# First norm of a two-layer token trunk: shift rows on TensorE, scale blocks on VectorE, modulation applied by ScalarE, loads reordered

## The diff under test

All 8 shift blocks are now made by TensorE: the two vectors are the stationary operand (`c_col`, 2 columns) and 512 columns of weights stream past them, 8 matmuls for each of two groups of four blocks. ScalarE copies the resulting two rows to SBUF (`p_row`), and four small matmuls against the identity turn them into columns, to which VectorE adds the bias (`shift_add`). VectorE makes only the 8 scale blocks, one for each tile. VectorE multiplies the tile by the broadcast reciprocal root in one instruction; ScalarE applies scale and shift twice, once rounded into `u_hi` and once in float32 back into `u32`, and VectorE subtracts the two. The loads are reordered: the first quarter of the shift weights comes ahead of `x`, the constants and the broadcast vectors come after `x`. TensorE does the second group of rows after the first norm's statistics and starts its first tile after that group's bias is added.

```diff
@@ -55,10 +55,7 @@
 V_ROWS = V_C + 2 * KT
 
 
-ADA_PE = 2
-ADA_SEQ = [(0, KT), (0, KT + 1)]
-for _kt in range(2, KT):
-    ADA_SEQ += [(0, KT + _kt), (0, _kt)]
+ADA_SEQ = [(0, KT + kt) for kt in range(KT)]
 ADA_FIRST = len(ADA_SEQ)
 ADA_SEQ += [(0, b) for b in range(2 * KT, ADA_BLKS)] + [(1, b) for b in range(ADA_BLKS)]
 ADA_N = len(ADA_SEQ)
@@ -214,8 +211,9 @@
 
 
         c_b = raw[:, 3, :].rearrange("p (s n) -> p s n", s=2)
-        p_unit = ar(a_v, UNIT).rearrange("p (b k n) -> p b k n", b=ADA_PE, k=KT)
-        t_unit = [ar(a, UNIT) for a in (a_q, a_f0, a_f1, a_qp, a_ks, a_a)] + [raw[:, 2, :]]
+        p_unit = [ar(a, 2 * UNIT) for a in (a_q, a_qp)]
+        p_row = arena[0:2, a_sg + D:a_sg + 2 * D].rearrange("p (b n) -> p b n", b=2)
+        t_unit = [ar(a, UNIT) for a in (a_f1, a_a, a_v)] + [raw[:, 2, :]]
 
         def ada_buf(n):
 
@@ -291,7 +289,8 @@
 
         vec_in, const_in, mask_in, c_in = sem("vec_in"), sem("const_in"), sem("mask_in"), sem("c_in")
         x_in = [sem(f"x_in{i}") for i in range(2)]
-        ada_p_in = sem("ada_p_in")
+        ada_p_in = [sem(f"ada_p_in{i}") for i in range(4)]
+        row_mm, row_ev = sem("row_mm"), sem("row_ev")
         ada_t_in = [sem(f"ada_t_in{i}") for i in range(ADA_FIRST // 2)]
         ada_in = [sem(f"ada_in{i}") for i in range(6)]
         shift_mm, shift_ready = sem("shift_mm"), sem("shift_ready")
@@ -396,8 +395,6 @@
         @block.sync
         def _(sp):
             sp.dma_start(vec[:], vecs).then_inc(vec_in, 16)
-            sp.dma_start(c_b.rearrange("p s n -> p (s n)"), cb_in).then_inc(c_in, 16)
-            sp.dma_start(cst[:], cf32).then_inc(const_in, 16)
 
             def slot_free(u):
 
@@ -418,17 +415,25 @@
             def load_x(b):
                 sp.dma_start(h[:, 4 * b:4 * b + 4, :], xt[:, 4 * b:4 * b + 4, :]).then_inc(x_in[b], 16)
 
+            def load_p(q):
+                sp.dma_start(p_unit[q // 2][:, q % 2 * UNIT:(q % 2 + 1) * UNIT],
+                             ada_p[:, q * UNIT:(q + 1) * UNIT]).then_inc(ada_p_in[q], 16)
+
+            load_p(0)
             load_x(0)
-            sp.dma_start(p_unit.rearrange("p b k n -> p (b k n)"), ada_p).then_inc(ada_p_in, 16)
+            load_p(1)
             load_x(1)
+            sp.dma_start(cst[:], cf32).then_inc(const_in, 16)
+            sp.dma_start(c_b.rearrange("p s n -> p (s n)"), cb_in).then_inc(c_in, 16)
             load_t(0)
             load(0)
+            load_p(2)
+            load_p(3)
             load_t(1)
+            load(1)
             load_t(2)
-            load(1)
-            for k in range(3, ADA_FIRST // 2):
-                load_t(k)
             load(2)
+            load_t(3)
             load(3)
             sp.dma_start(msk_in, masks).then_inc(mask_in, 16)
             for u in range(4, U0["moe"]):
@@ -575,11 +580,25 @@
             nc.scalar.activation(lbt[:, 0:2, :], lbt[:, 0:2, :], ACT.Exp).then_inc(e_ready, 1)
             nc.scalar.activation(c_col[:], vec[:, V_C:V_C + 2 * KT].rearrange("p (s k) -> p k s", s=2),
                                  ACT.Silu).then_inc(silu_ready, 1)
+            for kt in range(KT):
+                square(0, 0, kt)
+            act.wait_ge(row_mm, 1)
+            nc.scalar.activation(p_row[:, 0, :], B[0][0:2, :], ACT.Copy).then_inc(row_ev, 1)
             act.wait_ge(c_in, 16)
             for s_ in range(2):
                 nc.scalar.activation(c_b[:, s_, :], c_b[:, s_, :], ACT.Silu).then_inc(silu_ready, 1)
-            for kt in range(KT):
-                square(0, 0, kt)
+
+            def affine(kt):
+
+                act.wait_ge(gain_ready, kt + 1)
+                if kt % 4 == 0:
+                    act.wait_ge(shift_ready, kt // 4 + 1)
+                act.wait_ge(hn_ready, kt + 1)
+                for dst in (u_hi[:, kt], u32[:, kt % 4]):
+                    for s_, a, b in ((0, 0, CTX), (1, CTX, NTOK)):
+                        ins = nc.scalar.activation(dst[:, a:b], u32[:, kt % 4, a:b], ACT.Identity,
+                                                   scale=gain[:, 0, 0, kt, s_:s_ + 1], bias=mod[:, 0, kt, s_:s_ + 1])
+                ins.then_inc(uh_ready, 1)
 
             def first():
 
@@ -588,9 +607,10 @@
                 act.wait_ge(bcast_mm, 1)
                 nc.scalar.activation(rs_b, B[6][:], ACT.Copy).then_inc(rs_ready, 1)
                 for kt in range(KT):
-                    if kt < ADA_PE:
-                        act.wait_ge(shift_ready, 1)
-                    mod_hi(0, 0, 0, kt)
+                    if kt == 1:
+                        act.wait_ge(row_mm, 2)
+                        nc.scalar.activation(p_row[:, 1, :], B[1][0:2, :], ACT.Copy).then_inc(row_ev, 1)
+                    affine(kt)
                     his(1)
                 his(2)
                 for hh in range(HEADS):
@@ -928,24 +948,31 @@
                     dve.wait_ge(sq_ready, kt + 1)
                     tt(sq_sum, sq[:, 0] if kt == 1 else sq_sum, sq[:, kt % 2], ALU.add).then_inc(sq_used, 2 if kt == 1 else 1)
                     dve.wait_ge(sq_used, kt + 1)
+                dve.wait_ge(const_in, 16)
+
+                def shift_add(g):
+                    dve.wait_ge(shift_mm, g + 1)
+                    tt(mod[:, 0, 4 * g:4 * g + 4, :], B[2 + g][:, 0:8].rearrange("p (b s) -> p b s", s=2),
+                       bc(vec[:, V_BADA + 4 * g:V_BADA + 4 * g + 4], 2), ALU.add).then_inc(shift_ready, 1)
+
+                shift_add(0)
+                stats(0, 0)
                 dve.wait_ge(silu_ready, 3)
                 ada(1)
-                dve.wait_ge(const_in, 16)
-                stats(0, 0)
-                ada(1)
-                dve.wait_ge(shift_mm, 1)
-                tt(mod[:, 0, 0:ADA_PE, :], B[7][:, 0:2 * ADA_PE].rearrange("p (b s) -> p b s", s=2),
-                   bc(vec[:, V_BADA:V_BADA + ADA_PE], 2), ALU.add).then_inc(shift_ready, 1)
-                dve.wait_ge(shift_ready, 1)
                 dve.wait_ge(rs_ready, 1)
                 for kt in range(KT):
                     gain_of(0, 0, kt, kt + 1)
                     dve.wait_ge(x_in[kt // 4], 16)
-                    mod_scaled(0, 0, 0, kt, rs_b)
-                    if kt + 2 < KT:
-                        ada(2)
-                    mod_lo(0, 0, 0, kt)
+                    if kt >= 4:
+                        dve.wait_ge(u_ready, kt - 3)
+                    tt(u32[:, kt % 4], h[:, kt], rs_b, ALU.mult).then_inc(hn_ready, 1)
+                    if kt == 1:
+                        shift_add(1)
+                    if kt + 1 < KT:
+                        ada(1)
                     los(1)
+                    dve.wait_ge(uh_ready, kt + 1)
+                    tt(u_lo[:, kt], u32[:, kt % 4], u_hi[:, kt].bitcast(f32), ALU.subtract).then_inc(u_ready, 1)
                 for n_ in (2, 1):
                     ada(n_)
                     los(1)
@@ -1270,6 +1297,7 @@
                     i = n - ADA_FIRST
                     if n == ADA_FIRST:
                         pool.wait_ge(mean_sq, 1)
+                        pool.wait_ge(shift_ready, 2)
                     if n == ADA_WO:
                         pool.wait_ge(diff_mm[0], HEADS)
                     pool.wait_ge(ada_done, max(ADA_FIRST, ADA_FREE[i]))
@@ -1378,7 +1406,6 @@
 
 
             pe.wait_ge(ones_ready, 4)
-            pe.wait_ge(const_in, 16)
             pe.wait_ge(silu_ready, 1)
 
             def take_sub():
@@ -1451,16 +1478,30 @@
                     for _ in range(4):
                         proj_block(c0)
                 else:
-                    pe.wait_ge(ada_p_in, 16)
-                    for b in range(ADA_PE):
+                    def shift_rows(g):
                         for kt in range(KT):
-                            ins = mm(B[7][:, 2 * b:2 * b + 2], p_unit[:, b, kt, :], c_col[:, kt, :],
+                            if kt % 4 == 0:
+                                pe.wait_ge(ada_p_in[2 * g + kt // 4], 16)
+                            ins = mm(B[g][0:2, :], c_col[:, kt, :], p_unit[g][:, kt * 512:(kt + 1) * 512],
                                      start=(kt == 0), stop=(kt == KT - 1))
-                    ins.then_inc(shift_mm, 1)
+                        ins.then_inc(row_mm, 1)
+
+                    def shift_cols(g):
+                        pe.wait_ge(row_ev, g + 1)
+                        for b in range(4):
+                            ins = mm(B[2 + g][:, 2 * b:2 * b + 2], p_row[:, g, b * 128:(b + 1) * 128], ident[0:2, 0:2],
+                                     start=True, stop=True)
+                        ins.then_inc(shift_mm, 1)
+
+                    shift_rows(0)
+                    pe.wait_ge(const_in, 16)
+                    shift_cols(0)
                     stats(0, 0)
                     spread(0, 0)
+                    shift_rows(1)
+                    shift_cols(1)
                     pe.wait_ge(rs_ready, 1)
-                    pe.wait_ge(shift_ready, 1)
+                    pe.wait_ge(shift_ready, 2)
```

(2 more changed lines are left out.)

## What the kernel has to compute

```python
mod_l = (silu(c) @ w_ada[l] + b_ada[l]).reshape(B, 6, 1, D)      # vectors for the latent tokens
mod_c = (silu(c_ctx) @ w_ada[l] + b_ada[l]).reshape(6, 1, 1, D)  # and for the context tokens
u_lat = rms_norm(h_lat, norm_w[l, 0]) * (1 + mod_l[:, 1]) + mod_l[:, 0]   # scale is part 1, shift is part 0
u_ctx = rms_norm(h_ctx, norm_w[l, 0]) * (1 + mod_c[1]) + mod_c[0]
z = concatenate([u_ctx, u_lat]) @ w_in[l]                        # 1024 -> 3072 columns
# then a gated linear recurrence and a pooling group on z, output projection,
# a SwiGLU feed-forward (layer 0) or top-2-of-8 expert SwiGLU (layer 1), final norm
```

## Where the time went without the edit

| what | value |
|---|---|
| median of 3 runs | 1955.29 us (1954.01 to 1959.0) |
| profiled execution, its span | 1955.67 us, 1953.9 us |
| TensorE, VectorE, ScalarE busy | 94%, 80%, 55% of the span |
| 0 to 11.8 us: TensorE, VectorE busy | 0.0, 3.0 us |
| 11.8 to 32 us: TensorE, VectorE busy | 12.4, 14.9 us |
| 32 to 80 us: TensorE, VectorE, ScalarE busy | 39.0, 45.8, 12.1 us of 48 |
| 80 to 97 us: TensorE, VectorE, ScalarE busy | 15.3, 16.9, 9.7 us of 17 |
| a 128x512 float32 product on VectorE | 0.69 us |
| a 128x1024 `w_lo` on VectorE | 1.22 us |
| a 128x256 Identity or a 128x1024 `w_hi` on ScalarE | 0.50 us, 1.06 us |
| DMA from 12 to 32 us | 418 to 430 GB/s |
| landing of `x` tiles 0 to 3 and 4 to 7 | 9.2 us, 14.2 us |

### Its profile

One profiled execution on the slowest core, in us unless ns is written; L12 is line 12 of the kernel. 1 busy time (PEld: TensorE's weight loads), 2 busy tenths in 40 slices (PEclk: granted clock), 3 DMA queues, 4 the chain that ended last, 5 costly groups with the idle time before them and its releaser, 6 DMA issues.

```text
span 1953.9 us, 25627 instructions
## 1 busy us (share of the span) xinstructions
PE 1846.2 (94%) x8932; PEld 1542.8 (79%) x8932; DVE 1561.2 (80%) x1884; ACT 1079.1 (55%) x1252; POOL 96.5 (5%) x133
## 2 busy tenths in 40 slices
PE   5899988899999989998999999999999999999997
PEld 4688877788887878897788787887878878788775
DVE  7985778767677746566699898998989989899896
ACT  3312132322223233224587888878888788887875
POOL 0000002000000010001000000000000000000100
PEclk9999999899999999999799999999999999999998
DMA  7421233355554423126499999999999999999993
GB/s 307 171 97 67 91 140 119 111 191 196 202 185 172 157 81 108 65 78 252 163 386 365 368 374 355 386 363 371 370 359 385 363 369 375 357 381 368 382 383 135
DMA packets 76384, 495.55 MB, mean 254 GB/s; under 512 B 8608, under 2 KB 8864, under 8 KB 22688
## 3 DMA queue, kind: packets, MB, share of 16 engines
q1 hardware_dynamic: 61488, 439.65, 58.5%
q0 software_dynamic: 14832, 55.06, 8.0%
HBM read 486.80 MB, written 7.86 MB: 253 GB/s over the span
## 4 chain that ended last, share of the span: by engine, by line
PE 83%; DVE 8%; issue 3%; ACT 3%; DMA 1%; POOL 1%; ACTq 0%; DVEq 0%; SPq 0%; POOLq 0%
PE bank L1356 19%; PE bank L1358 19%; PE bank L1357 18%; PE bank L1767 5%; PE bank L1770 5%; PE bank L1768 5%; PE bank L1498 4%; DVE w_lo L799 1%; DVE spill L881 1%; PE bank L1728 1%; ACT w_hi L542 1%; DVE arena L808 1%; DVE arena L881 1%; DVE w_lo L808 1%; PE bank L1364 1%
## 5 line engine op out<-in xcount | busy, mean ns | idle before, releaser
L808 DVE TENSOR_TENSOR w_lo<-raw,w_hi 128x1024 fp32r<-128x1024 f32 x452 | 547.5, 1232 | 74.3 <-ACT w_hi L542 57.2
L542 ACT ACTIVATE w_hi<-raw 128x1024 fp32r<-128x1024 f32 x452 | 473.2, 1062 | 99.3 <-PE bank L1358 77.0
L1356 PE MATMUL bank<-w_hi,u_hi 128*128 128x512 f32 x1008 | 403.2, 400 | 12.1 <-DVE w_lo L808 8.9
L1358 PE MATMUL bank<-w_hi,u_lo 128*128 128x512 f32 x1008 | 394.0, 391 | 0.0
L1357 PE MATMUL bank<-w_lo,u_hi 128*128 128x512 f32 x1008 | 393.1, 390 | 0.0
L1356 PE MATMUL bank<-u_hi,w_hi 128*128 128x512 f32 (+1 forms) x912 | 349.4, 383 | 28.1 <-DVE w_lo L799 15.4
L1357 PE MATMUL bank<-u_lo,w_hi 128*128 128x512 f32 (+1 forms) x912 | 344.9, 378 | 0.0
L1358 PE MATMUL bank<-u_hi,w_lo 128*128 128x512 f32 (+1 forms) x912 | 344.5, 378 | 0.0
L808 DVE TENSOR_TENSOR w_lo<-arena,w_hi 128x1024 fp32r<-128x1024 f32 x224 | 271.5, 1222 | 11.8
L542 ACT ACTIVATE w_hi<-arena 128x1024 fp32r<-128x1024 f32 x224 | 236.1, 1061 | 54.7 <-PE bank L1770 54.7
L529 ACT ACTIVATE w_hi<-raw 128x1024 fp32r<-128x1024 f32 x130 | 136.2, 1055 | 198.0 <-PE bank L1358 176.4
(11 more groups left out here) (182 smaller groups left out, 1705.4 us busy)
## 6 DMA issues: line engine op xcount, KB each, us to landing
raw<-in_ms SPq DMA_DIRECT2D x226, 1024.0 KB, 7.1
arena<-in_ms SPq DMA_DIRECT2D x112, 1024.0 KB, 7.1
raw<-in_ws SPq DMA_DIRECT2D x68, 1024.0 KB, 4.9
raw<-in_ada_t POOLq DMA_DIRECT2D x72, 512.0 KB, 3.8
arena<-in_ada_t SPq DMA_DIRECT2D x6, 1024.0 KB, 20.8
arena<-in_ada_t POOLq DMA_DIRECT2D x8, 512.0 KB, 6.4
h<-in_xt SPq DMA_DIRECT2D x2, 1024.0 KB, 9.0
y_rows<-arena POOLq DMA_DIRECT2D x4, 512.0 KB, 8.2
```

The source lines that it names most:

```text
L542: nc.scalar.activation(w_hi[:, (S0["moe"] + s) % NS, :], half_of(m_slot(n % NRM), s % 2, 0), ACT.Copy).then_inc(hi_done, 1)
L808: return nc.vector.tensor_tensor(out, a, b, op)
L1356: mm(out, lh, rh, start=start, stop=False)
L1358: return mm(out, ll, rh, start=False, stop=stop)
```

## Expected

VectorE was taken to bound the kernel where the change acts, at 7.74 us a tile; tiles ending at 80 us instead of 86.4 and an earlier weight load gain 10 us, giving 1945.5 us, range 1941.5 to 1951.5.

## On the chip

Faster: a run takes 0.61% less time than it did.

The changed kernel takes 1944.98 us (median of 8 runs, 1939.4 to 1948.96), the kernel before 1956.75 us in its 8 runs (1951.56 to 1959.0). The ratio is 0.9939 with a 95% interval of 0.9923 to 0.9954, so the gain is 9 to 15 us and 0.6% in the middle. The time lies inside the range of 1941.5 to 1951.5 us. The profiled execution took 1948.82 us, one of the slower ones of the 8, with a span of 1947.0 us and a mean granted clock of 0.970, as low as in any of the 8.

A forecast was written before the change was run, and what follows sets the result against it.

The forecast's parts named there:

- VectorE bounds the kernel before, and TensorE takes over: First norm's tiles: VectorE's step falls from 7.74 us to about 5.5, so TensorE sets the pace at 5.5.
- The price ahead of the first tile: Second group of shift rows costs 8 to 9 us, then 2; first tile starts at 36 us instead of 34.4.
- The end of the tiles: First norm: eight tiles at 5.5 us each end at 80 us instead of 86.4.
- The wait behind the tiles: Last tile to scan: weight load issued some 9 us sooner, scan starts near 87.5 us instead of 97.49.
- Nothing behind gives it back: Behind the scan's start: the 10 us gained stay, since the chain there is TensorE and VectorE work of same kind.
- The rival: Ahead of first tile: float32 rows stay at 2 us each, time about 1956 us; chance of within 0.3% 0.18.

## Afterwards

### Why the prediction came out right, and which of its steps missed

**The main cause.** The kernel is 11.8 us faster by the medians (1956.75 to 1944.98 us, ratio 0.9939) because VectorE makes 8 modulation blocks instead of 14 in the first norm, so that TensorE no longer waits for it at each tile. VectorE's step from tile to tile fell from 7.74 to 4.95 us, under the 5.46 us of TensorE's 24 matmuls, and the scan behind the tiles (the first step of the recurrence) starts at 85.9 us instead of 97.5. Two runs show it from both sides. With six blocks' worth of reductions put back on VectorE and all else of the change kept, the step was 7.36 us, the scan started at 98.6 us and the kernel took 1962.0 us, which is 6.5 us above the kernel before (the last section has the reason as far as it is known). With only the six blocks left out of the kernel before, and nothing else changed, the step was 5.39 us, the scan started at 84.0 us and the kernel took 1941.8 us.

**VectorE bounds the kernel before, and TensorE takes over.** That was the prediction's ground, and it held. The step was put at 5.5 us and measured 4.95: the durations were added up from separate rows, but an instruction on VectorE starts some 0.08 us before the one ahead of it has ended, and the next start is 0.19 us behind the gain's and not 0.4. The error had no effect, as TensorE sets the pace either way.

**The price ahead of the first tile.** TensorE makes the shift in two groups of streamed rows, four blocks each. The first group was to hide under the loads, and the second to cost 8 to 9 us and then 2 us for copy, transposition and bias, with the first tile at 36 us. Measured: 8.19 us, 0.59, 1.06 and 0.2, and the first tile at 36.1 us. The broadcast was to end near 25 us, as in the kernel before or up to 1 us sooner; it ended at 25.9, against 25.6 before. The price was read from a matmul after idle, which took 2.1 us in two instructions, and from the rate at which other matmuls speed up: the two instructions of a 512-column float32 matmul began 0.43 us apart at the full rate and 0.85 us at the half. Leaving the second group out moved the scan by only about 2.4 us of its own, because the first tile then waits for VectorE and begins at the half rate.

**The end of the tiles.** The prediction put it at 86.4 us before and 80 after. After it was 79.7 us; before it was 89.4, so this step missed by 3 us: TensorE began the sixth tile at 72.9 us and did the last three one after another at 5.5 us each, well behind VectorE, which had done its part of the tiles at 80.9 us. The gain up to there was thus 9.7 us and not 6.4.

**The wait behind the tiles.** From the last tile to the scan, 11.1 us (86.4 to 97.5) were to become 7.5 (80 to 87.5), by an earlier load of weights: 3.6 us gained. The load was issued 14 us sooner (66.9 against 80.9 us), not 9, but took 8.7 us to land instead of 5.4. TensorE's wait between the last tile and the token-major piece fell from 1.4 to 0.4 us, and with the wait before the scan the stretch went from 8.1 to 6.2 us, 1.9 us gained. These two terms miss in opposite directions: 6.4 + 3.6 was forecast and 9.7 + 1.9 measured, so the sum (10 against 11.6 us at the scan) came out close in part by luck.

**Nothing behind gives it back.** In the medians this held: 11.6 us at the scan, 11.8 us at the end. In the single profiled execution it did not: the lead was 6.9 us at the end, and the section on the hardware shows where it went. Its TensorE had a mean granted clock of 0.970, against 0.975 in the profiled execution of the kernel before. The forecast named no such term. Single executions of the changed kernel differ by up to 9.6 us, about as much as the whole gain.

**The rival.** The time was to be about 1956 us if the rows had stayed at the slow rate of 2 us a matmul. At that rate they took 1.7 us a matmul, and only for the first few: of the first group, the first five of 16 instructions began 0.85 us apart and the later ones 0.43, 9.3 us in all.

**The parts that were not weighed.** The order of the loads brings the scan 4.4 us sooner (with the old order the scan started at 90.3 us and the kernel took 1944.0 us, which the timed runs as they stand don't tell from the changed kernel). Scale and shift on ScalarE bring 2.2 us at the scan, or 4.0 counted from the first tile; with them back on VectorE the step was 5.33 us, still under TensorE's, but the load behind the tiles and the sigmoids came late, and the kernel took 1948.3 us.

### What to carry to other kernels

Where one engine's step sets the pace of a pipeline, compare it with the next engine's step for the same tile: the gain of taking work away ends there, here at 5.46 us a tile. Work of a matrix times two vectors goes to TensorE cheaply when the vectors stay and the weights stream, 8.2 us for 512 columns by 1024 here. That is 2.05 us for a block of 128 outputs, where VectorE spends 2.4. It was never set against the form with the weights stationary at one clock: that took 6.96 us for two blocks at the half rate throughout. The work can also fill time in which TensorE would be idle and then start at the half rate. Follow the lead from mark to mark through both traces, and compare the granted clocks, before a difference of a few us at the end is explained by the change.

### What the runs showed of the hardware

**The lead changes later, with TensorE's clock.** Starts of the same matmuls in each profiled execution, as differences to the kernel before in us (by the matmuls' own starts, up to 0.1 us from the chain's), and last the ratio of the timed runs in us:

| kernel | scan of layer 0 | scan of layer 1 | last broadcast | by the ratio of timed runs |
|---|---|---|---|---|
| changed | -11.7 | -7.1 | -6.9 | -11.9 |
| six blocks' reductions put back on VectorE | +1.1 | +5.9 | +6.2 | +6.5 |
| loads in the old order | -7.3 | -9.7 | -9.7 | -9.4 |
| VectorE applies scale and shift | -9.6 | -8.1 | -8.1 | -6.6 |
| without the second group of rows | -16.4 | -16.6 | -17.1 | -12.7 |
| kernel before with six blocks left out | -13.6 | -15.5 | -16.2 | -14.3 |

TensorE's instructions behind the scan of layer 0 are the same in all of them, yet from there on the kernels lose up to 5.1 us on the kernel before or gain up to 2.6. The largest single loss of the changed kernel's profiled execution comes right behind the scan. Its chain of waits there, against the kernel before's at the same work:

```profile
90.41 4.59 PE bank L1539 x32
94.99 0.53 PE bank L1384
95.53 0.43 PE bank L1385
95.95 0.43 PE bank L1386
```

```profile
102.12 3.79 PE bank L1498 x32
105.90 0.29 PE bank L1356
106.19 0.23 PE bank L1357
106.42 0.23 PE bank L1358
```

The granted clock is 0.57 from 92 to 100 us in the changed kernel, and the lead falls from 11.7 to 8.5 us. It is back at 11.8 us where the kernel before has reached 225 us. Another such stretch is the norm of layer 1. Windows of the kernel before and of the changed one, shifted by the lead (stretch, its length, busy us and instructions of TensorE, weight loads, VectorE, ScalarE and GpSimd, granted clock, DMA share, GB/s):

```profile
726.00:732.00 6.00, 2.21 (x5) 1.16 (x6) 5.95 (x14) 5.08 (x10) 0.00 (x0) 0.61 0.50 175
732.00:740.00 8.00, 8.00 (x32) 6.51 (x31) 8.00 (x22) 5.31 (x11) 0.00 (x0) 0.87 0.01 4
```

```profile
716.70:722.70 6.00, 2.07 (x2) 0.50 (x2) 5.03 (x11) 4.83 (x9) 0.00 (x0) 0.50 0.48 169
722.70:730.70 8.00, 7.69 (x23) 6.17 (x24) 8.00 (x22) 4.69 (x11) 0.00 (x0) 0.66 0.02 6
```

TensorE idles there between statistics and first tile in both, but the granted clock is back at the full level sooner in the one (0.87 against 0.66 of it over the second stretch), and between the statistics and the scan of layer 1 the changed kernel's lead falls from 9.7 to 7.1 us. The Trainium skill, "TensorE: Matmul & The Clock Gate", section "What's actually happening", says that the throttled state is the default and activity releases it, with the levels of 1.2 and 2.4 GHz. The spacings of 0.43 and 0.23 us for 512 columns agree with two levels. Which stretch is caught at the half rate differs between executions and kernels.

**The time of a single execution goes with its mean granted clock.** The changed kernel took 1948.96 us at 0.970 and 1939.4 at 0.977, the kernel before 1960.33 at 0.972 and 1951.12 at 0.979. Over 62 executions of all these kernels, the distance of an execution's time from its kernel's mean and the same distance of its clock have a correlation of -0.92, and 0.01 of the clock goes with 11.7 us. With this slope, an estimate of each kernel at one clock of 0.975, against the kernel before (1956.3 and 1956.4 us in its two sets of runs):

| kernel | mean clock of its runs | mean time, us | at 0.975, estimate | against the kernel before |
|---|---|---|---|---|
| before, two sets | 0.9761, 0.9751 | 1955.0, 1956.2 | 1956.3, 1956.4 | |
| changed | 0.9736 | 1944.4 | 1942.8 | -13.5 |
| six blocks' reductions put back on VectorE | 0.9718 | 1960.9 | 1957.1 | +0.8 |
| loads in the old order | 0.9769 | 1944.9 | 1947.0 | -9.3 |
| VectorE applies scale and shift | 0.9730 | 1947.8 | 1945.4 | -10.9 |
| without the second group of rows | 0.9717 | 1940.1 | 1936.3 | -20.0 |
| kernel before with six blocks left out | 0.9765 | 1941.4 | 1943.1 | -13.3 |

At one clock the change gains 13.5 us, 1.9 more than the profiled execution showed at the scan. That execution was late before its first tile: its broadcast began at 23.84 us, and at 21.6 to 21.9 us in three of the altered kernels with the same instructions and loads up to there, since its statistics ran at the half rate throughout (3.57 us against 1.94 to 2.46). So the scan of the changed kernel is likely some 2 us sooner in other executions. The kernel with the reductions put back is within 1 us of the kernel before, as its scan has it (+1.1 us), so most of the 6.5 us by which it is slower goes with its lower clock. The old order of loads costs 4.2 us against the changed kernel (4.4 at the scan), and scale and shift on VectorE 2.6 us (2.2 at the scan). In the profiled execution with the reductions put back, the first matmuls of the scan took 5.48 us where they took 3.85 in the kernel before, and it lost 2.6 us more at layer 1's norm. Why its runs all had a clock of 0.974 or less isn't settled, and the estimate says that time and clock go together, not what sets the clock.

**A granted clock of 1.00 at the start is no full rate.** In the kernel before, the profile has 1.00 up to 32 us. But the statistics' 16 instructions took 3.43 us there (0.21 us apart), and 1.94 us in the kernel without the second group (0.11 us apart), where streaming rows had run ahead of them. The spacing of matmuls of known size tells the rate more surely than this row, and the mean clocks above count such a start as full.
